# Two more weight buffers in both expert stages, joined result sums in the second, and a smaller descriptor scratch

## The diff under test

- Both layers have eight weight buffers. The seventh is new room (`spare`); its first load is issued when the stage before routing is done. The eighth is `h_tok`, in the second layer together with the idle context half of `x`; its first load waits until the rows are stored to HBM. `fills` counts loads per buffer. In the first layer a second pass would also wait for the gathered results that share `h_tok`.
- The room comes from the scratch that holds the descriptors of GpSimd's gathers, whose size is now given as 2048.
- In the second layer the results of several experts are stacked into groups of up to 128 rows: six groups of whole 64-row parts (the last with two 32-row experts in it), one of the four 32-row remainders, one of the three last experts. One product per 512 columns and 128 tokens sums a group. ScalarE copies the results to the rows of their group (2 or 4 copies where there was 1), and VectorE sorts the slot numbers into the order of the groups ahead of the first expert (20 small copies where there was one), builds one spreading matrix and does one gating and adding per group instead of per expert.
- Signals that GpSimd gives once per stage share one semaphore (left out below).

```diff
...
             n0 = chunks[0]
-            buffers = [b[:, :] for b in extra] + [chunk(n0 + r)[:, :] for r in range(RING)]
+            def two(b):
+                return [b[:, h * 2048:(h + 1) * 2048] for h in range(2)]
+            buffers = [two(b) for b in extra] + [two(chunk(n0 + r)) for r in range(RING)]
+            entered = stage_done.n
+            buffers.append(two(sb(mem, f"spare{l}", [P, KT * COLS])))
...
+            buffers.append(two(h_tok[:, :, :].rearrange("p m d -> p (m d)")))
...
                 for j in range(N_BUF):
-                    if j >= len(extra):
+                    if j == N_BUF - 2:
+                        sp.wait_ge(stage_done.sem, entered)
+                    elif j == N_BUF - 1:
+                        sp.wait_ge(h_stored, 16 * nt)
+                    elif j >= len(extra):
...
                             freed(j)
+                            if j == N_BUF - 1:
+                                sp.wait_ge(yg_added, p * nt + nt)
...
         n_tok = nt * P
+        wide = [w >= 64 for w in widths]
+        rest = [w % 64 for w in widths]
+        off = [64 if w else 0 for w in wide]
+        wides = [sum(wide[:e]) for e in range(N_EXP + 1)]
+        rests = [sum(r > 0 for r in rest[:e]) for e in range(N_EXP + 1)]
+        parts = [wides[e] + rests[e] for e in range(N_EXP + 1)]
...
+        groups, at_row = [[]], 0
+        wide_ones = [(e, 0, 64) for e in range(N_EXP) if wide[e]]
+        narrow = [(e, 2, 32) for e in range(N_EXP) if rest[e] and not wide[e]]
+        for e, table, n in wide_ones + narrow:
+            if at_row + n > P:
+                groups.append([])
+                at_row = 0
+            groups[-1].append((e, table, at_row, n))
+            at_row += n
+        thirds = [e for e in range(N_EXP) if wide[e] and rest[e]]
+        assert len(thirds) == 4 and thirds == list(range(4)) and groups[1][-1][0] == 3
+        groups.insert(2, [(e, 1, 32 * q, 32) for q, e in enumerate(thirds)])
+        NG, N_YE = len(groups), 3
+        after = [g[-1][0] for g in groups]
+        after[2] = 4
+        assert all(a < b for a, b in zip(after, after[1:])) and after[-1] == N_EXP - 1 and after[-2] < N_EXP - 2
+        sum_of = {a: g for g, a in enumerate(after)}
+        home = {(e, table == 1): (g, row, n) for g, group in enumerate(groups) for e, table, row, n in group}
...
             n0 = chunks[0]
-            buffers = [b[:, :] for b in extra] + [chunk(n0 + r)[:, :] for r in range(RING)]
+            def two(b):
+                return [b[:, h * 2048:(h + 1) * 2048] for h in range(2)]
+            buffers = [two(b) for b in extra] + [two(chunk(n0 + r)) for r in range(RING)]
+            entered = stage_done.n
+            buffers.append(two(sb(mem, f"spare{l}", [P, KT * COLS])))
...
+            buffers.append([x[:, 0:2, :].rearrange("p m d -> p (m d)"), h_tok[:, :, :].rearrange("p m d -> p (m d)")])
...
-                def sum_up(p, e, i):
...
-                    last = e >= N_EXP - 2
-                    new, done = e != N_EXP - 1, e != N_EXP - 2
+                def sum_up(p, g, i):
...
+                    last = g == NG - 1
...
                     if i == 0:
-                        pe.wait_ge(spread_ready, p * N_EXP + (e + 1))
-                        pe.wait_ge(ye_ready, p * parts[N_EXP] + (parts[e + 1] + 2))
-                    pe.wait_ge(hg_ready, p * 32 + (2 * min(e + 3, N_EXP - 1) + 4))
+                        pe.wait_ge(spread_ready, p * NG + (g + 1))
+                        pe.wait_ge(ye_ready, p * parts[N_EXP] + (parts[after[g] + 1] + 2))
+                    pe.wait_ge(hg_ready, p * 32 + (2 * min(after[g] + 3, N_EXP - 1) + 4))
                     if not last:
-                        pe.wait_ge(added, p * 2 * N_EXP + (2 * e + i + 2))
+                        pe.wait_ge(added, p * 2 * NG + (2 * g + i + 2))
                     elif i:
-                        pe.wait_ge(added, p * 2 * N_EXP + (2 * N_EXP - 2))
-                    t = slice(i * P, (i + 1) * P)
-                    for a in range(2 * wide[e]):
-                        mm = pe.matmul(to[a][:, :], spread[SA * a:SA * a + SA, e % 2, 0, t],
-                                       ye[SA * a:SA * a + SA, e % 2, 0:COLS], start=new, stop=(rest[e] == 0 and done))
-                    if rest[e]:
...
-                        for late in range(2):
-                            if late:
-                                pe.wait_ge(half_summed, p * 4 * rests[N_EXP] + (4 * rests[e] + 2 * i + 2))
-                            for a in range(2):
-                                q = 2 * a + late
-                                mm = pe.matmul(to[a][:, 256 * late:256 * late + 256],
-                                               spread[SB * q:SB * q + SB, e % 2, 1, t], ye[SB * q:SB * q + SB, e % 2, COLS:],
-                                               start=(new and not wide[e] and not late), stop=(late == 1 and done))
-                                if not late:
-                                    mm.then_inc(half_summed, 1)
+                        pe.wait_ge(added, p * 2 * NG + (2 * g + 2))
+                    K = sum(n for _, _, _, n in groups[g])
+                    for a in range(2):
+                        mm = pe.matmul(to[a][:, :], spread[0:K, g % 2, i * P:(i + 1) * P],
+                                       ye[0:K, g % N_YE, a * COLS:(a + 1) * COLS], start=True, stop=True)
...
                 def finish(p, e):
-                    act.wait_ge(summed, p * 2 * N_EXP + (2 * e + 2))
                     if wide[e]:
+                        g, row, n = home[e, False]
+                        act.wait_ge(summed, p * 2 * NG + max(2 * g, 4))
                         act.wait_ge(down_done, p * parts[N_EXP] + (parts[e] + 5))
-                        act.activation(ye[:, e % 2, 0:COLS], bank[6][:, :], ACT.Copy).then_inc(ye_ready, 1)
+                        for a in range(2):
+                            ins = act.activation(ye[row:row + n, g % N_YE, a * COLS:(a + 1) * COLS],
+                                                 bank[6][SA * a:SA * a + n, :], ACT.Copy)
+                        ins.then_inc(ye_ready, 1)
                     if rest[e]:
+                        g, row, n = home[e, wide[e]]
+                        act.wait_ge(summed, p * 2 * NG + max(2 * g, 4))
                         act.wait_ge(down_done, p * parts[N_EXP] + (parts[e + 1] + 4))
-                        act.activation(ye[:, e % 2, COLS:], bank[7][:, 0:256], ACT.Copy).then_inc(ye_ready, 1)
+                        for q in range(4):
+                            ins = act.activation(ye[row:row + n, g % N_YE, 256 * q:256 * q + 256],
+                                                 bank[7][SB * q:SB * q + n, 0:256], ACT.Copy)
+                        ins.then_inc(ye_ready, 1)
...
-                def weigh(p, e):
...
-                    dve.wait_ge(summed, p * 2 * N_EXP + (2 * e + 2))
-                    for b, table in lanes(e):
-                        ins = dve.tensor_scalar(spread[:, e % 2, b, :], token_no[:, :], slot_of[:, table, e:e + 1],
-                                                slot_of[:, table, N_EXP + e:N_EXP + e + 1], ALU.is_equal, ALU.mult)
-                    ins.then_inc(spread_ready, 1)
...
-                def add_sums(p, e, i):
-                    dve.wait_ge(summed, p * 2 * N_EXP + (2 * e + i + 5))
+                def weigh(p, g):
...
+                    K = sum(n for _, _, _, n in groups[g])
+                    dve.wait_ge(summed, p * 2 * NG + (2 * g + 2))
+                    dve.tensor_scalar(spread[0:K, g % 2, :], token_no[0:K, :], slot[0:K, 0, g:g + 1],
+                                      slot[0:K, 1, g:g + 1], ALU.is_equal, ALU.mult).then_inc(spread_ready, 1)
...
+                def add_sums(p, g, i):
+                    dve.wait_ge(summed, p * 2 * NG + (2 * g + i + 5))
                     m = tiles[i]
-                    last = e == N_EXP - 1
+                    last = g == NG - 1
...
                                                 gateb[:, 1, int(m < CT), cols], ALU.mult)
-                    ins.then_inc(added, 2 if last else 1)
+                    ins.then_inc(added, 1)
...
                     dve.wait_ge(slots_made, p + 1)
-                    dve.tensor_copy(slot_of[:, :, :], bank[6][:, 0:96].rearrange("p (b e) -> p b e", b=3))
+                    for g, group in enumerate(groups):
+                        for e, table, row, n in group:
+                            dve.tensor_copy(slot[row:row + n, :, g],
+                                            bank[6][row:row + n, 0:96].rearrange("p (b c e) -> p b c e", b=3, c=2)
+                                            [:, table, :, e])
...
-    nc = bacc.Bacc("TRN2", target_bir_lowering=False, num_devices=1)
+    nc = bacc.Bacc("TRN2", target_bir_lowering=False, num_devices=1,
+                   dynamic_dma_scratch_size=2048)
...
         arrays[f"in_{name}"] = a
...
```

(77 more changed lines are left out.)

## The computation

```python
def moe(h, router_w, router_b, w1, w3, w2):          # N_EXPERTS 16, TOP_K 2, D 1024, D_FF_EXPERT 512, float32
    ...                                              # router: comb holds two weights per token
    for e in range(N_EXPERTS):
        y = y + comb[:, e:e + 1] * ((jax.nn.silu(h @ w1[e]) * (h @ w3[e])) @ w2[e])
    return y
...
for l in range(DEPTH):                               # DEPTH 2; the mixer of each layer comes ahead of this
    h_lat = modulate(x_lat, norm_ffn_g[l], sh2, sc2).reshape(B * S, D)
    if last:
        y_lat = moe(h_lat, ...)
    else:
        y = moe(jnp.concatenate([h_lat, h_ctx], axis=0), ...)
        x_ctx = x_ctx + cg2 * y[B * S:].reshape(B, L, D)
    x_lat = x_lat + g2 * y_lat.reshape(B, S, D)
```

## Where the time went without the edit

| profile of one execution | |
|---|---|
| its own time / span | 2613.36 us / 2611.4 us |
| mean granted clock of TensorE | 0.961 |
| PE / DVE / ACT / POOL busy | 93% / 36% / 18% / 4% |
| HBM read | 489.63 MB, of it expert weights 96 + 96 transfers of 1 MB |
| issue to landing, such a transfer (median) | 11.3 us (extra buffers), 14.0 us (ring) |
| expert products of the first layer | about 504 to 792 us of the span |
| expert products of the second layer | about 1015 to 1286 us |

### Profiler output for the unedited kernel

The page is one execution under the profiler, slowest core; times in us unless marked ns, Lnnn a source line. Parts: engine busy times, 40 slices in busy tenths (PEclk is TensorE's granted clock), DMA queues, the critical chain, the costliest instruction groups (busy, mean ns, idle before and its releaser), DMA issues.

```text
span 2611.4 us, 30295 instructions
## 1 busy us (share of the span) xinstructions
PE 2422.5 (93%) x11848; PEld 1603.1 (61%) x11848; DVE 943.0 (36%) x2293; ACT 464.1 (18%) x1023; POOL 112.4 (4%) x180
## 2 busy tenths in 40 slices
PE   6999999599974986998799999999999999999999
PEld 3565654333422454333458888888885888888874
DVE  1345321411103443344516884123210688412220
ACT  2223321211103321110101122011100112101210
POOL 0000000000001001000000004000000000400000
PEclk8999999799996996999799999999999999999999
DMA  8403389389996424999844344434343433444442
GB/s 270 130 33 113 116 291 337 145 305 357 380 389 214 139 95 163 321 371 384 308 147 138 129 143 148 161 129 161 134 172 113 150 130 130 161 154 136 140 143 105
DMA packets 293245, 501.69 MB, mean 192 GB/s; under 512 B 22896, under 2 KB 115312, under 8 KB 293104
## 3 DMA queue, kind: packets, MB, share of 16 engines
q1 hardware_dynamic: 282336, 474.39, 51.9%
q0 software_dynamic: 4096, 14.16, 1.7%
q10 hardware_dynamic: 6672, 11.21, 1.2%
HBM read 489.63 MB, written 10.09 MB: 191 GB/s over the span
## 4 chain that ended last, share of the span: by engine, by line
PE 85%; SPq 6%; DVE 4%; DMA 3%; issue 1%; DVEq 1%; ACT 1%; ACTq 0%; POOL 0%; POOLq 0%
PE bank L2971 35%; PE bank L2957 5%; SPq L972 3%; PE bank L1946 3%; PE bank L670 3%; PE bank L1958 3%; PE bank L3082 3%; PE bank L3092 3%; SPq L555 3%; PE bank L1099 3%; PE bank L2441 2%; PE bank L2337 2%; PE bank L284 2%; PE bank L704 1%; DMA ring<-in_exp_w 1%
## 5 line engine op out<-in xcount | busy, mean ns | idle before, releaser
L2971 PE MATMUL bank<-hT,ring 128*128 128x256 f32 x3456 | 761.3, 381 | 6.0 <-DVE hT L3282 6.0
L2971 PEld LDWEIGHTS bank<-hT,ring 128*128 128x128 f32 x3456 | 653.8, 191 | 96.5 <-issue 9.4
L3403 DVE SCALAR_TENSOR_TENSOR y_conf<-y_glu,s_cw,y_conf 128x256 f32<-128x256 f32 x480 | 195.0, 479 | 0.8
L3501 DVE SCALAR_TENSOR_TENSOR y_conf<-bank,s_fw,y_conf 128x255 f32<-128x255 f32 (+1 forms) x176 | 72.7, 476 | 214.5 <-ACT y_conf L3225 212.9
L2957 PE MATMUL bank<-ring,hT 128*128 128x512 f32 (+1 forms) x320 | 121.3, 542 | 6.1 <-DVE hT L3282 6.1
L2957 PEld LDWEIGHTS bank<-ring,hT 128*128 128x128 f32 x320 | 57.4, 195 | 70.6 <-issue 68.7
L1946 PE MATMUL bank<-ring,hT 128*128 128x384 f32 (+1 forms) x224 | 89.5, 543 | 0.0
L1958 PE MATMUL bank<-ring,hT 128*128 128x384 f32 (+1 forms) x224 | 88.4, 538 | 0.0
L842 DVE TENSOR_TENSOR hidA<-sgT,bank 128x256 f32<-128x256 f32 x16 | 6.7, 421 | 208.8 <-ACT sgT L796 97.1
L3225 ACT ACTIVATE y_conf<-bank,s_fb,s_fw 128x256 f32<-128x256 f32 x88 | 42.5, 563 | 192.4 <-PE bank L2971 192.4
L3082 PE MATMUL bank<-y_gates,ring 128*128 128x256 f32 x352 | 76.1, 379 | 0.0
(11 more groups left out here) (540 smaller groups left out, 2980.5 us busy)
## 6 DMA issues: line engine op xcount, KB each, us to landing
extra<-in_exp_w SPq DMA_DIRECT2D x96, 1024.0 KB, 11.3
ring<-in_exp_w SPq DMA_DIRECT2D x96, 1024.0 KB, 14.0
ring<-in_ada_w SPq DMA_DIRECT2D x24, 2048.0 KB, 9.8
ring<-in_w_in SPq DMA_DIRECT2D x24, 2048.0 KB, 7.6
ring<-in_w_up SPq DMA_DIRECT2D x44, 1024.0 KB, 7.2
ring<-in_w_in SPq DMA_DIRECT2D x32, 1024.0 KB, 7.7
ring<-in_w_down SPq DMA_DIRECT2D x8, 2048.0 KB, 7.8
ring<-in_w_attn_out SPq DMA_DIRECT2D x4, 2048.0 KB, 8.1
```

Source lines behind the costliest of these rows:

```text
L2971: mm = pe.matmul(b, w[:, k, j * P:(j + 1) * P], moving(k), start=(k == 0), stop=(k == KT - 1))
L3403: ins = dve.scalar_tensor_tensor(conf[:, f, :], src, cw[:, f, k:k + 1], conf[:, f, :], ALU.mult, ALU.add)
```

## Timing with the edit

Change in run time: -0.92%.

The changed kernel takes 2588.08 us (median of 4 runs, 2585.3 to 2591.37) beside 2611.82 us for the kernel before on the same chip: ratio 0.9908, 95% interval 0.9895 to 0.9921, faster by 0.9%. The profiled execution has a span of 2586.9 us.

The account below looks back on a forecast made before the run. The prediction took the weight stream to set the end of both expert stages: 10 us gained in the first layer plus 19 in the second, less about 2, gives 27 us and 2586 us, range 2573 to 2603 us.

Parts of the forecast that it names:

- The weight stream sets the end of both expert stages: Both expert stages: late on, the stream runs at 385 to 395 GB/s while TensorE idles 10.7 and 13.0 of 40 us.
- 4.2 MB less at the end of each stream: Both layers: two added 2 MB buffers take about 11 us at 385 GB/s off each; 10 taken in the first.
- the bytes loaded ahead of the stream count and that routing time pays for them: Both layers: weight in SBUF before the stream starts counts; added loads run during routing, at DMA shares 0.26 and 0.15.
- Joined sums free TensorE early in the second layer: Second layer's summing products: 15 to 20 us of work go; the early half is worth about 8 us more.
- 20 small copies ahead of the first expert: Second layer, VectorE: 20 copies replace one, at some 0.2 us each, delaying the start by about 3 us.
- Fewer sums at the end: End of the second layer's expert stage: fewer summing products gain about 3 us.
- what ScalarE and VectorE get has room: Second layer: apart from the 20 copies, the added VectorE and ScalarE work has room; no cost was given.
- the strongest way to the other side: First layer: small scratch makes eight result gathers run one after another, 42 us, about 30 more, giving 2616 us.
- About 2 us off for clock and contention: Whole kernel: about 2 us deducted from the summed gain for a lower clock and contention.

## Afterwards

### Why the forecast of the sum held, and which steps failed

The prediction was 2586 us and faster with a chance of 0.90; 2588.08 us was measured, 0.9908 of the time before. The main cause of the gain is the two added weight buffers: with the joined sums kept and six buffers the kernel took 2610.86 us (0.9994 of before), with eight buffers and sums per expert as before 2590.62 us (0.9924). They keep the weight stream about 4.3 MB further ahead, up to the point in each expert stage where TensorE begins to wait for weights (85.3 MB moved 200 us after the first product of the first layer, where six buffers had moved 81.1).

1. The weight stream sets the end of both expert stages: held. With eight buffers it still runs at 393 GB/s between 740 and 780 us, with TensorE busy 29.4 of 40 us, and at 393 GB/s between 1210 and 1250 us with TensorE busy 23.8 of 40. The Trainium skill, page "DMA: Bandwidth & Descriptors", section "Specifications", puts the HBM limit per core at about 358 GB/s, worked out as 716 GB/s of a stack shared by two cores, and the fabric ceiling at 435. The 393 GB/s lie between them, and the measurement decides: with one core at work 358 was no limit.
2. 4.2 MB less at the end of each stream, 11 us at 385 GB/s, cut to 10 in the first layer: held in size. The first layer's experts became 9.2 us shorter; in the second the way from the first product to the down product of the last expert but one became 10.6 us shorter (250.2 to 239.6, both with joined sums).
3. The reason given for it, that the bytes loaded ahead of the stream count and that routing time pays for them: failed, and this is the step that was wrong in mechanism. With the first loads of the added buffers held back until the first expert was under way the kernel took 2591.39 us (0.9933), where that reason asks for about 2608. While TensorE sets the pace, in the fuller experts, the stream has spare time and fills every free buffer anyway: in the first layer the kernel with held-back loads was 4.2 MB behind at the first product (15.1 MB moved against 19.3) and level 80 us later (41.2 MB both). What counts is how far the stream is ahead when the pace passes to it. In the second layer the spare time was too short: 2.0 MB were still missing 200 us after the first product (78.9 against 80.9 MB). By the traces, loading during routing is worth 3.9 us there and nothing in the first layer; by the ratios to the kernel before, 0.9933 (0.9917 to 0.9950) against 0.9908 (0.9895 to 0.9921), whose intervals just overlap, its size is not settled.
4. Joined sums free TensorE early in the second layer, about 8 us: held. 7.9 us with six buffers (258.1 to 250.2) and 9.0 us with eight (248.6 to 239.6). With six buffers, 200 us after the first product, the stream had moved 76.5 MB with joined sums and 73.5 without. The estimate behind it was low, 27 us of TensorE for the joined products: their records are busy 33.3 us, after 48.7 before, so 15.4 us of records went, at the lower edge of the 15 to 20 that were forecast.
5. 20 small copies ahead of the first expert cost about 3 us: held. They run from 1002.8 to 1006.0 us, some 0.16 us each, and norm and routing take 2.5 us longer.
6. Fewer sums at the end bring 3 us: failed in sign. The end became 3.2 us longer, and with it the second layer gave 12.7 us and not the 19 forecast. The chain of waits of the changed kernel shows it, with start, length and what:

```profile
1253.24 2.61 PE bank L1172 x32
1255.87 0.05 ACT ye L1272
...
1256.64 0.38 ACT ye L1272
1257.02 0.39 ACT ye L1272
1257.41 0.04 issue
1257.45 3.79 PE bank L1191 x4
1261.27 0.69 DVE gated L1338
```

The timeline has these products, the first four records and four more, as one piece of 5.54 us:

```profile
1257.45 5.54 PE L1191 MATMUL bank<-ye,spread 96*128 96x512 f32 x8 [1.63 <-ACT ye L1272]
```

In the kernel before the same place read:

```profile
1281.65 1.86 PE bank L1136 x32
1283.51 0.68 PE bank L1167 x4
1284.19 0.04 issue
1284.24 0.93 PE bank L1167 x8
1285.17 0.04 issue
1285.21 0.72 PE bank L1167 x6
1285.94 0.02 issue
1285.96 0.69 DVE gated L1311
```

Before, half of the sum of the last expert but one ran right behind the last down product and covered the single copy of the last expert's result (0.39 us from 1283.58 us on), and the last expert's first sum was done 2.5 us after that product. Now one sum holds the last three experts, so all of it waits for the last; ahead of it stand four copies in a row, and then come products of 96 rows that take 3.79 us. In all 5.4 us pass from the end of the last product to the first gating where 2.5 us did; the last product itself takes 2.61 us where it took 1.86. The prediction had said that what ScalarE and VectorE get has room; at the very end of the stage there is none. The lower clock has the larger share. TensorE stood idle for 1.6 us during the copies; the first four records behind them took 3.79 us at a granted clock of 0.51 (1.2 GHz), the next four, of the same form, 1.75 us at 1.00 (2.4 GHz). In the kernel before the clock was 1.00 from 1281.6 to 1286 us. By these numbers, as an estimate, the low level cost 2.0 us between the last product and the first gating, and the copies with the later sum the other 0.9 us. That the idle time behind the copies brought the clock down was not tried apart.

7. The gathers, the strongest way to the other side, were to go one after another with the small scratch and cost 30 us: this did not happen. With the scratch alone the kernel took 2612.78 us, ratio 1.0006 (0.9996 to 1.0016), the first two gathers started 1.28 us apart as before (800.04 and 801.32 us), and ScalarE could start on the first tile 5.3 us after the second of them, where it was 5.2. The 5.2 us that were taken for the landing of the first gather belong to the second, which completes the first tile; the forecast did not hang on it. The Trainium skill, page "SBUF — State Buffer", section "SBUF size: 192, 224, or 256?", states that this scratch takes 16 KiB of each partition; no run here measures its size. One added buffer takes 16 KiB of each partition as well (4096 float32 numbers). No run here shows how small the scratch can get before gathers suffer.
8. About 2 us off for clock and contention: the other way. The two stages gave 9.2 + 12.7 = 21.9 us of the 24.5 us of the spans. Another 1.0 us came ahead of the first expert and 1.7 us in the second layer's mixer, whose work the change leaves alone. That mixer took between 152.3 and 155.3 us over seven profiles, without order by buffers, so the 1.7 us are not credited to the change. Nor is the 1.0 us: the first product came between 504.40 and 507.40 us over the same profiles.

The sum came out within 2.1 us in part by luck: a forecast too good by 6 us for the second layer's end met 2.7 us found outside the stages and a deduction of 2 us that was not needed.

### What to carry to other kernels

Where one stage goes from bound by compute to bound by its stream, added buffers can be worth about their load time at the end (two gave 9.2 and 10.6 us here, for 11 us of loads), even if they are first filled after the stage has begun, as long as enough spare time follows; look for the stretch where DMA has spare time before reserving idle time ahead of the stage for it. Bundling small products pays while the engine that runs them sets the pace, and costs where the last bundle waits for its last member: keep the last bundle small and its copies few. A reserve such as a descriptor scratch is worth one run by itself, since the room it gives up may hold another buffer (here the cut cost nothing that can be measured).

### What the runs showed of the hardware

- A DMA share close to 1 did not mean the full rate. At shares of 0.97 to 1.01 the changed kernel moved 351 to 364 GB/s between 1050 and 1090 us; with the first loads of the added buffers held back it moved 367 to 391 GB/s at 1.04 and 1.05 in the same stretches, and so caught up on part of its delay. The share alone does not give the rate, though: between 1020 and 1030 us the changed kernel moved 348 GB/s at 1.03.
- ScalarE's copies from a bank cost by their columns, not their partitions. Groups by form, the kernel before and then the changed one:

```profile
L1246 ACT ACTIVATE ye<-bank 128x256 f32<-128x256 f32 x9 | 3.5, 385 | 47.6 <-PE bank L1136 47.6
```

```profile
L1272 ACT ACTIVATE ye<-bank 32x256 f32<-32x256 f32 x36 | 13.5, 375 | 41.4 <-PE bank L1172 41.1
```

One copy of 128 rows took 385 ns and each of the four copies of 32 rows 375 ns, so cutting it by partitions made it four times as dear (1.53 us for the four in a row at the end of the stage).
- Four records of the same 96-row product took 3.79 us at a granted clock of 0.51 and 1.75 us at 1.00, one right behind the other, after TensorE had been idle for 1.6 us.
